# Neighbourhood attention by head pairs in row and column halves of TensorE, bias and maximum in one instruction, keys and values loaded during the recurrence

**Trace summary.** The page is one execution under the profiler, slowest core; times in us unless marked ns, Lnnn a source line. Parts: engine busy times, 40 slices in busy tenths (PEclk is TensorE's granted clock), DMA queues, the critical chain, the costliest instruction groups (busy, mean ns, idle before and its releaser), DMA issues. The chain is left out here.

```text
span 7304.5 us, 136454 instructions
## 1 busy us (share of the span) xinstructions
PE 6163.0 (84%) x57020; PEld 3989.3 (55%) x57020; DVE 3052.3 (42%) x5486; ACT 2091.9 (29%) x4176; POOL 658.0 (9%) x644
## 2 busy tenths in 40 slices
PE   6999968992887589998989999599738865999989
PEld 1444438881665356665434444488626643666644
DVE  0233334444444545554313333344444443555533
ACT  0111113330343234553111111133214322555421
POOL 0000004431000000000000000243210000000000
PEclk9999989995998789999999999799869987999999
DMA  7111122214000100001331111222220011000023
GB/s 272 51 46 53 46 71 75 68 58 116 13 13 23 42 17 11 10 12 64 138 129 50 49 51 54 74 76 68 86 66 14 14 33 39 11 10 11 10 107 121
DMA packets 357962, 414.52 MB, mean 57 GB/s; under 512 B 130678, under 2 KB 286838, under 8 KB 356398
## 3 DMA queue, kind: packets, MB, share of 16 engines
q1 hardware_dynamic: 331056, 330.43, 14.2%
q0 software_dynamic: 17552, 67.25, 2.8%
q10 hardware_dynamic: 8816, 8.96, 0.4%
HBM read 263.23 MB, written 143.33 MB: 56 GB/s over the span
## 5 line engine op out<-in xcount | busy, mean ns | idle before, releaser
L585 PE MATMUL a_ps_p<-a_w,a_hT 128*128 128x512 f32 (+1 forms) x3808 | 1606.2, 582 | 0.6 <-DVE a_hT L439 0.6
L585 PEld LDWEIGHTS a_ps_p<-a_w,a_hT 128*128 128x128 f32 x3808 | 720.8, 190 | 848.2 <-issue 821.3
L2065 PE MATMUL t_ps_s<-l_kT_all,t_qT 96*128 96x512 f32 (+1 forms) x1920 | 862.4, 564 | 25.9 <-DMA t_qT<-mla_q 15.7
L2003 DVE TENSOR_REDUCE t_part<-t_ps_s 128x1 f32<-128x1536 f32 (+1 forms) x384 | 516.3, 1358 | 334.5 <-PE t_ps_s L2065 334.4
L1975 ACT ACTIVATE t_probs<-t_ps_s,t_top 128x1024 f32<-128x1024 f32 (+1 forms) x576 | 512.0, 897 | 251.6 <-DVE t_top L2008 251.6
L2076 PEld LDWEIGHTS t_ps_t<-t_ident,t_probs 128*128 128x128 f32 x3456 | 400.0, 141 | 239.4 <-issue 227.4
L2076 PE MATMUL t_ps_t<-t_ident,t_probs 128*128 128x128 f32 x3456 | 519.4, 277 | 1.1 <-DVE t_probsT L2013 0.7
L397 ACT ACTIVATE a_proj<-a_ps_p 128x512 f32<-128x512 f32 (+1 forms) x238 | 139.5, 586 | 1323.1 <-PE a_ps_p L585 1316.6
L2384 PE MATMUL e_ps_y<-e_w,e_mT 128*128 128x512 f32 x1088 | 478.2, 598 | 14.3 <-DMA e_w<-w_out 14.3
L2088 PE MATMUL t_ps_o<-t_probsT,l_v_all 128*64 128x128 f32 x6912 | 462.3, 278 | 0.0
L1981 ACT ACTIVATE t_probsT<-t_ps_t 128x512 f32<-128x512 f32 x480 | 286.5, 597 | 609.1 <-PE t_ps_t L2076 609.1
(11 more groups left out here) (281 smaller groups left out, 8479.2 us busy)
## 6 DMA issues: line engine op xcount, KB each, us to landing
s_feat<-conv_rwkv SPq DMA_DIRECT2D x68, 704.0 KB, 5.1
m_w<-w_mod SPq DMA_DIRECT2D x12, 2048.0 KB, 7.8
a_w<-w_in SPq DMA_DIRECT2D x12, 2048.0 KB, 18.1
conv_rwkv<-a_cv SPq DMA_DIRECT2D x34, 640.0 KB, 2.9
feat_attn<-a_fT SPq DMA_DIRECT2D x34, 576.0 KB, 3.5
a_x<-stream SPq DMA_DIRECT2D x34, 512.0 KB, 3.8
e_x<-stream POOLq DMA_DIRECT2D x34, 512.0 KB, 5.9
e_mix<-mix_tok SPq DMA_DIRECT2D x34, 512.0 KB, 5.4
```

Of the source, the lines that this page charges most:

```text
L585: mm = nc.tensor.matmul(ps_p[c % 4][:, 0:hi - lo], hT[:, k, :], w[:, k, lo:hi], start=(k == 0), stop=(k == KD - 1))
L2003: nc.vector.tensor_reduce(part[:, e, c:c + 1], ps_s[:, lo:hi], AX, ALU.max)
L2065: mm = nc.tensor.matmul(ps_s[:, lo:hi], qT[:, t % 2, 2 * hp + e, :], keys.kT[:, 2 * hp + e, lo:hi], start=True, stop=True)
```

**Old kernel.**

| | us |
|---|---|
| median of 3 runs (7325.96 to 7329.12) | 7326.27 |
| the profiled execution, its own time | 7306.01 |
| its span | 7304.5 |
| PE busy (share) | 6163.0 (84%) |
| DVE busy | 3052.3 (42%) |
| ACT busy | 2091.9 (29%) |
| POOL busy | 658.0 (9%) |

**Computes.**

```python
s_loc = einsum('bqhd,bjkhd->bhqjk', q_r, k_b) * scale + bias
s_loc = where(col_mask[:, None, :], s_loc, NEG_INF).reshape(B, H, GRID_W, kr * GRID_W)
s_ctx = einsum('bqhd,bchd->bhqc', q_r, k_ctx) * scale
p = softmax(concatenate([s_loc, s_ctx], -1), -1)
o = einsum(p_loc, v_b) + einsum(p_ctx, v_ctx)
```

**Patch.**

- `LocalKeys` holds the neighbourhood keys and values of the layer in SBUF, across three phases. `phase_scans` issues their transfers from SyncE: in each of its first 16 steps one piece of keys and one of values, in the first also the context keys and values; it waits for all of them at its end. `phase_neighbourhood` loads only the constants, bias windows and queries, by head pair.
- The loop goes over 3 head pairs and 16 query tiles, 48 pairs in a layer. Scores of the two heads contract over 64 rows each, head 0 on rows 0 to 63 and head 1 on rows 64 to 127, in turn, to two bank pairs of PSUM. Edge tiles also have 832 keys, the ninth block masked by `tail`.
- One `tensor_tensor_reduce` for each head of an interior tile writes the negated biased scores into `probs` and their minimum into `top`. An edge tile takes two for each head and a small reduction. ScalarE's exponential works in place on all 832, negates again and gives the sums.
- Transposes of a pair: 4 of head 0 (group 0), 4 of head 1 (group 1), 2 of 64 columns (group 3), 4 of context (group 2). ScalarE moves groups 0 and 2, VectorE 1 and 3.
- Values: the head's 64 value columns are stationary and the transposed probabilities move; the two heads write the two halves of the PSUM partitions. The result is copied, transposed back and divided by the sums.
- Values run two pairs behind the scores (`LAG = 2`), with three buffers of probabilities and one of transposed probabilities.
- Bias tables: 4 parts for each head pair; those of the first pair ahead of the loop, those of the next pair at tiles 4, 6, 8 and 10, in a third transpose bank.
- SyncE sends each pair's 128 output columns, from four buffers.

The diff, cut to its core:

```diff
+class LocalKeys:
+    def load(self, core, sp, l, i, sem):
...
+        sp.dma_start(self.kT[:, :, i * P:(i + 1) * P], d["feat_attn"][D_NA:2 * D_NA, cols].rearrange("(h p) n -> p h n", p=P)).then_inc(sem, 16)
+        sp.dma_start(self.v[:, i, :], d["vn_tok"][cols, :]).then_inc(sem, 16)
@@ phase_scans, sync
                     if m + 1 < NT:
                         halves(m + 1)
+                    if m < NQ:
+                        local.load(core, sp, l, m, S("local_in"))
...
+                sp.wait_ge(S("local_in"), 16 * local.n_pieces())
@@ phase_neighbourhood, sync
-                sp.wait_ge(ones_done, 3)
...
+                sp.dma_start(flip[:, :], d["flip"]).then_inc(const_in, 16)
+                sp.dma_start(col_mask[:, :], d["col_mask"]).then_inc(const_in, 16)
+                load_windows(0)
+                load_q(0)
+                sp.dma_start(ident[:, :], d["ident"]).then_inc(const_in, 16)
+                for hp in range(1, HP):
+                    load_windows(hp)
+                    load_q(hp)
@@ scalar
+                def exp(i, e):
+                    act.wait_ge(score_read, 2 * i + e + 1)
+                    if i > 3:
+                        act.wait_ge(out_done, i - 3)
+                    nc.scalar.activation(probs[:, i % 3, e, :], probs[:, i % 3, e, :], ACT.Exp, scale=-1.0, bias=top[:, i % 2, e:e + 1],
+                                         accum_out=sums[:, i % 4, e:e + 1]).then_inc(exp_done, 1)
+                for i in range(n_pairs + LAG):
+                    v = i - LAG
+                    if 0 <= v < n_pairs:
+                        act.wait_ge(turn_done[0], v + 1)
+                        copy(probsT[:, 0, 0:4, :], ps_t[0][:, :, :]).then_inc(turn_moved[0], 1)
+                        act.wait_ge(turn_done[2], v + 1)
+                        copy(probsT[:, :, 5:7, :], ps_t[0][:, :, :].rearrange("p (e k) n -> p e k n", e=2)).then_inc(turn_moved[2], 1)
+                    if i < n_pairs:
+                        exp(i, 0)
+                        exp(i, 1)
@@ vector
+                def scores(i):
+                    dve.wait_ge(score_done, i + 1)
...
+                        for e in range(2):
+                            nc.vector.tensor_tensor_reduce(probs[:, i % 3, e, :], ps_s[:, e, 0:NA_KEYS], bias_in[:, hp % 2, e, :], -1.0, 3.0e38,
+                                                           ALU.add, ALU.min, top[:, i % 2, e:e + 1]).then_inc(score_read, 1)
...
+                for n in range(4):
+                    build(n)
+                for i in range(n_pairs + LAG + 1):
+                    v, o = i - LAG, i - LAG - 1
+                    if o >= 0:
+                        dve.wait_ge(value_done, o + 1)
+                        nc.vector.tensor_copy(oT[:, :], ps_o[:, 0, 0:P]).then_inc(o_moved, 1)
+                        nc.vector.reciprocal(rsum[:, :], sums[:, o % 4, :])
+                    if 0 < i <= n_pairs and builds(i - 1) is not None:
+                        build(builds(i - 1))
+                    if 0 <= v < n_pairs:
+                        dve.wait_ge(turn_done[1], v + 1)
+                        nc.vector.tensor_copy(probsT[:, 1, 0:4, :], ps_t[1][:, :, :]).then_inc(turn_moved[1], 1)
+                        dve.wait_ge(turn_done[3], v + 1)
+                        nc.vector.tensor_copy(probsT[0:GRID, :, 4, :], ps_t[2][0:GRID, 0:2, :]).then_inc(turn_moved[3], 1)
+                    if o >= 0:
+                        dve.wait_ge(back_done, o + 1)
...
+                        nc.vector.tensor_tensor(out[:, o % N_OUT, :].rearrange("p (h e) -> p h e", e=HD), ps_o[:, 0, P:2 * P].rearrange("p (h e) -> p h e", e=HD),
+                                                rsum[:, :].unsqueeze(2).broadcast_to([P, 2, HD]), ALU.mult).then_inc(out_done, 1)
+                    if i < n_pairs:
+                        scores(i)
@@ tensor
+                    for at, keys in ((0, local.kT[:, hp, key:key + CHUNK]), (CHUNK, local.kT[:, hp, nine:nine + GRID]), (NA_LOCAL, local.kT_ctx[:, hp, :])):
+                        for e in range(2):
+                            width = keys.shape[1]
+                            mm = nc.tensor.matmul(ps_s[:, e, at:at + width], qT[half[e], hp, t * P:(t + 1) * P], keys[half[e], :], start=True, stop=True)
...
+                def multiply(v):
+                    if v > 0:
+                        pe.wait_ge(out_done, v)
+                    for k in (0, 1, 2, 3, 4, 5, 6):
...
+                        rows = slice(0, GRID) if k == 4 else slice(0, P)
+                        for e in range(2):
+                            mm = nc.tensor.matmul(ps_o[half[e], 0, 0:P], val, probsT[rows, e, k, :], start=(k == 0), stop=(k == 6))
...
+                for i in range(n_pairs + LAG + 1):
+                    v, o = i - LAG, i - LAG - 1
+                    mid = 0 <= v < n_pairs
+                    if mid:
+                        for g in (0, 1, 3):
+                            turn(v, g)
+                    if o >= 0:
+                        pe.wait_ge(o_moved, o + 1)
+                        nc.tensor.transpose(ps_o[:, 0, P:2 * P], oT[:, :], ident[:, :]).then_inc(back_done, 1)
+                    if i < n_pairs:
+                        score(i)
+                    if mid:
+                        turn(v, 2)
+                        multiply(v)
+                    if i < n_pairs and builds(i) is not None:
+                        build(builds(i))
```

More of the change, by code:

```diff
@@ L633, with phase_scans @@
 N_FEAT_PAR = 32
-def phase_scans(core, l):
+def phase_scans(core, l, local):
     nc, d = core.nc, core.dram
@@ L1470, in phase_neighbourhood @@
[L1470 to L1476, removed]
@@ L1477, in phase_neighbourhood @@
-        parts = [(h, a, b) for h in range(N_NA) for a, b in ((0, 8), (8, N_DR))]
+        bias = sb("n_bias", [P, 2, 2, N_DR, GRID])
+        bias_in = sb("n_bias_in", [P, 2, 2, NA_KEYS])
+        tail = sb("n_tail", [P, GRID + PAST])
+        probs = sb("n_probs", [P, 3, 2, NA_KEYS])
+        probsT = sb("n_probsT", [P, 2, 7, P])
+        part = sb("n_part", [P, 2, 2])
+        top = sb("n_top", [P, 2, 2])
+        sums = sb("n_sums", [P, 4, 2])
+        rsum = sb("n_rsum", [P, 2])
+        oT = sb("n_oT", [P, P])
@@ L1479, in phase_neighbourhood, with builds, parts_before @@
+        out_sent = [core.sem(f"n_out{i}_sent") for i in range(N_OUT)]
+        def builds(i):
+            hp, t = pairs[i]
+            return BUILD[t] + 4 * (hp + 1) if hp + 1 < HP and t in BUILD else None
+        def parts_before(i):
+            return 4 + sum(builds(k) is not None for k in range(i))
         with nc.Block() as block:
@@ L1490, in _ @@
[L1490 to L1511, removed]
@@ L1514, in _ @@
+                for k in range(N_OUT):
+                    sp.wait_ge(out_sent[k], 16 * (n_pairs // N_OUT))
             @block.gpsimd
             def _(pool):
[L1516 to L1533, removed]
@@ L1538, in _ @@
             @block.scalar
             def _(act):
[L1540 to L1544, removed]
-                    nc.scalar.activation(at.probs[:, u.p, 0:keys], scores[:, u.p, 0:keys], ACT.Exp,
-                                         bias=at.stat[:, u.p:u.p + 1]).then_inc(at.exp_done, 1)
-                def move(u):
-                    tiles = tiles_in if u.q.edge is None else tiles_edge
-                    for g in range(groups):
-                        at.to_sbuf(act, "act", lambda o, i: nc.scalar.activation(o, i, ACT.Copy), u, g, groups, tiles)
@@ L1639, in body, with build @@
-                def body(pair, before):
-                    for u, last in units_of(pair, before):
-                        score(u)
-                        if last:
-                            values(last)
-                values(Unit(over_queries(pe, body), UNITS - 1))
+                half = [slice(0, GRID), slice(GRID, P)]
+                def build(n):
+                    hp, e, k = n // 4, n // 2 % 2, n % 2
+                    lo = (2 * hp + e) * N_DR + SLOTS_A + k * HALF_N
+                    if n % 4 == 0:
+                        pe.wait_ge(win_in[hp], 16)
+                    for z in range(2):
+                        mm = nc.tensor.matmul(ps_t[2][half[z], :, :].rearrange("p k n -> p (k n)")[:, 0:HALF_N * GRID], flip[:, half[z]],
+                                              windows[:, lo - z:lo - z + HALF_N, :].rearrange("p m c -> p (m c)"), start=True, stop=True)
+                    mm.then_inc(bias_mm, 1)
```

250 lines of the change are left out of this document (164 added, 86 removed).

**Forecast.** It took the neighbourhood loop as bound by TensorE and one wait for ScalarE's copy. At 319.1 us a layer against 548.6 and 551.4, 461.8 us are saved: 7326.3 - 461.8 = 6864.5 us, range 6820 to 6945.

**Outcome.** Run time went down by 6.5%.

The changed kernel takes **6847.0 us** (median of 4 runs, 6840.1 to 6859.9), the kernel before 7327.7 beside it (4 runs): a ratio of 0.9346, 95% interval 0.933 to 0.9362. The prediction was 6864.5 (6820 to 6945). Later runs of both gave 6842.8 (5 runs) against 7314.5 (9 runs), a ratio of 0.9357 (0.9344 to 0.937). So some 472 to 481 us went.

The account below looks back on a forecast made before the run.

Parts of the forecast that it names:

- shape changes: TensorE's switches to row halves, column halves and the 64-row value block, and back: about 0.3 us each, 0.9 a pass.
- The interior pass: TensorE's work for one interior head pair in the neighbourhood loop: 5.6 us, bounds 5.3 to 5.8.
- Rival 2: Scores: row halves don't run side by side at 512 columns; passes of 7.1 us, kernel 7010; 5 in 100.
- Rival 1: VectorE's fused instruction costs two passes, T of 1.9 to 2.05 us; kernel 6939 to 6966; 8 in 100.
- Rival 4: VectorE takes several times as long per element because the running minimum feeds back; kernel 7427; 1 in 100.
- The ring: Loop from score to score through VectorE: 2.6 + 2T us, T one fused instruction; 4.7 at T = 1.05, hidden.
- Rival 3: Clock falls to 1.2 GHz in the neighbourhood loop, from a larger share of transposes; kernel about 7317; 2 in 100.
- The phase's sum: All terms of the neighbourhood phase in each layer: 319.1 us, against 548.6 and 551.4 before.
- next two passes, over the rate: The two passes behind the first two pairs, part of them at 1.2 GHz: 7.2 us over the rate.
- two passes without scores: Neighbourhood phase, each layer: two passes that have no scores, 8.0 us.
- The moved loads: 35 transfers on SyncE's queue in the recurrence, where it idles 6.4 us: costed at nothing; 32 us without that cover.
- Rival 5: The loads stretch the recurrence by 1 us a step; kernel 6897; 2 in 100.

Follow-up runs that it names:

- `unfused`: The changed kernel with the fused add and minimum taken apart into an add and a maximum, a drain between: 6929.8 us (one run).
- `lag1`: The changed kernel with turning and values one pair behind the scores instead of two (`LAG = 1`): 6939.2 us (one run).
- `before_loads`: The kernel before, with 35 loads of keys and values a layer added to the recurrence, used by nobody: 7338.1 us against 7326.8, ratio 1.0016.
- `outer`: The changed kernel with a pair's six score passes head by head instead of alternating: 6952.3 us.

**Why the prediction was right, and where it was not.**

**The rule and the total were right.** 6847.0 lies 17.5 us below the forecast, inside the likeliest case's own range (6820 to 6900), and the 461.8 us predicted were 472 to 481. The lower end of the range rests on a slip: half of 0.9 us of shape changes is 0.45, so the lower bound of a pass is 5.2 and not 5.3, and the range's end some 13 us lower; the measured time does not come near it.

**The interior pass** of 5.6 us measured 5.63, and each piece was tried by itself. Row halves at 512 columns side by side: scores 1.71 us with their change of shape, starts 7 ns apart, and 0.96 us more when taken apart. Values, 14 products at 0.109, with column halves: 1.14 us more when taken apart. The 0.3 for a change of shape: 0.30 for the one of three that was tried. Rival 2 fell with this.

**The fused instruction** at 1.05 us measured 1.02, with 0.95 between starts. Rival 1 is what `unfused` looks like (T of 2.04), and it would have cost 83 to 93 us (by the two medians and by the phases), within what was predicted for it (75 to 102). Rival 4 fell with the 1.02. The ring's form was right, its constant 2.4 for 2.6.

**Rival 3** fell: the loop was granted 1.00 and, with its cold start taken in, 0.98, with 15 transposes in each pass. The Trainium skill, TensorE: Matmul & The Clock Gate, Part 4, has transposes not count as TensorE being busy in the way of matmuls; at this share of them nothing of it shows. In `lag1` the clock fell behind waits of 2.0 us, and neither there nor in `unfused` behind waits of 0.7 to 0.8.

**The phase's sum** was 319.1 us and came to 307.9 in layer 0. Its terms, in the prediction's order:

| term | predicted | measured |
|---|---|---|
| start to first bias part | 10.5 | 9.1 |
| four bias parts | 10.4 | 9.2 |
| first two pairs | 8.7 | 7.9 (layer 1: 9.1) |
| next two passes, over the rate | 7.2 | 2.0 |
| 46 passes | 257.6 | 259.0 |
| eight bias parts in the loop | 8.4 | 7.2 |
| clock dips | 2.5 | 0 |
| two passes without scores | 8.0 | 10.1 |
| last pass to next phase | 5.8 | 3.4 |
| sum | 319.1 | 307.9 |

Layer 1 differs by more than 0.1 us in the first two pairs alone and sums to 309.3. The term that was mis-sized most is "The two passes behind them, part of them at 1.2 GHz, 7.2 over the rate". Layer 0, and then two lines of layer 1:

```profile
1812.90 2.40 PE L1712 MATMUL n_ps_s<-w_kT,n_qT 64*128 64x512 f32 x8
1818.74 1.30 PE L1712 MATMUL n_ps_s<-w_kT,n_qT 64*128 64x512 f32 x8 [2.47 <-DVE n_top L1655]
1820.83 2.40 PE L1736 MATMUL n_ps_t<-n_ident,n_probs 128*128 128x128 f32 x10
1823.31 0.36 PEld L1712 LDWEIGHTS n_ps_s<-w_kT,n_qT 64*128 64x128 f32 x4 [0.54 <-DVE n_top L1655]
...
5168.24 1.43 PE L1736 MATMUL n_ps_t<-n_ident,n_probs 128*128 128x128 f32 x10
5170.78 1.30 PE L1712 MATMUL n_ps_s<-w_kT,n_qT 64*128 64x512 f32 x8 [1.10 <-DVE n_top L1655]
```

In layer 0 the clock was up for the second pair's scores (1.30 us for eight records, 2.40 at 1812.90) and down again for the first pass: from 1820.83 to 1823.31 the granted clock was 0.50, and ten transposes took 2.40 us for 1.31. So "part of them at 1.2 GHz" was right. It cost next to nothing, because the third pair's scores wait for VectorE's reading of the second pair in any case: in layer 1, where the clock was back at the transposes (1.43), TensorE waited 1.10 us for the same instruction. Both layers come to 2.0 over the rate, this wait and one of 0.7 to 0.8 for ScalarE's copy, and the second of the two passes already takes 5.63. The two passes without scores were too low, since with nothing between them the transposes of group 2 wait for ScalarE's copy (1.11 us).

**The moved loads** are the step that failed: "I cost them at nothing." They cost 5 to 18 us in all. SyncE's idle time, the cover named, did cover its queue, as far as the waits in `before_loads` show; but the recurrences with the loads spent 12 us more at 1.2 GHz each, and most of the cost goes with that. The cost offsets about half of the 21 us by which the phases beat their sum; the median came out close partly by that luck. Rival 5's 32 us, by gaps behind SyncE, did not happen either.

**What to carry to other kernels.**

Two halves of TensorE's array share their time best when their instructions alternate, and the one change of the array's shape that was measured, there and back, cost as much as three passes of 128 columns: group by shape, and pad a lone half block with zeros where that saves a change. Before fusing, write down the ring from score to score with the new instruction in it (here 2.4 + 2T) against the engine's own work; it says at once which duration is hidden. And transfers moved into a "free" stretch of their queue can still lengthen that stretch, here together with more time at TensorE's lower clock, so measure them alone, in the old kernel.

**What the runs showed of the hardware.**

- Passes of the other half start before earlier ones of the first half, out of program order, by up to three records: in `outer` head 1's first record of 512 columns starts at 1983.588, head 0's last ones, of 64 and 256 columns, at 1983.638, 1983.749 and 1984.021. In both orders this keeps about 0.4 us of overlap a pair (0.96 measured for 1.4 expected, and 1.14 for 1.5). I had expected overlap only between neighbours. The Trainium skill, TensorE: Matmul & The Clock Gate, Part 3, says that matmuls start strictly in program order; the starts in these two traces and the periods speak against it.
- The add of 832 elements from PSUM with a running minimum costs the same 1.02 us as the add alone and as the maximum alone, and its accumulator is read in the shadow of the next.
- The same recurrence of 16184 TensorE instructions took from 605 to 640 us in 28 profiled instances, by a straight line half a microsecond for each one spent at 1.2 GHz.
